# Attention stage of a decoder layer: fox heads before the compressed unit, value products on both column halves, scaling on GpSimd

### What does this kernel compute?

```python
def masked_softmax(s, mask):
    p = jax.nn.softmax(jnp.where(mask, s, NEG_INF), axis=-1)
    return jnp.where(mask, p, 0.0)
...
        # nsa_attention, 8 heads in 2 key groups, head size 64
        p_cmp = masked_softmax(s, cmp_end[None, :] <= t[:, None])      # 63 compressed blocks
        o_cmp = jnp.einsum('bgrqc,bcgd->bqgrd', p_cmp, vc)
        ...
        o_slc = jnp.einsum('bgrqm,bgqmd->bqgrd', p, vs)                # all 16 blocks: plain causal attention
        ...
        o_win = jnp.einsum('bgrqk,bkgd->bqgrd', p, vw)                 # window of 512
        o = gb[..., 0:1] * o_cmp + gb[..., 1:2] * o_slc + gb[..., 2:3] * o_win
...
        # forgetting_attention, 8 heads, head size 64
        s = s + (cq[..., :, None] - cf[..., None, :])
        p = masked_softmax(s, kpos[None, :] <= t[:, None])
        o = jnp.einsum('bhqk,bkhd->bqhd', p, v)
...
    merged = jax.nn.sigmoid(gm_nsa) * (o_nsa @ w_up_nsa) + jax.nn.sigmoid(gm_fox) * (o_fox @ w_up_fox)
    return merged @ w_o
```

### What does the change do?

The order of the units becomes fox 0 to 7, compressed, slc, win. TensorE does own_chunk(5), the last of the query and gate projections, behind the scores of units 0 to 2 instead of ahead of those of unit 1. Value products of one head go by turns, by the parity of the key tile, to the two halves of the output partitions, so each head ends as two partial sums; ScalarE copies the one half over (heads_moved), VectorE adds (heads_joined), once behind the fox heads and once at the end. GpSimd does all scaling by the reciprocals but the compressed unit's, VectorE makes the low halves of all key stacks. The conversion of seven half pieces of the up projections' weights goes to units 10 to 16 (high, ScalarE) and one unit later each (low, VectorE); before, four halves stood at units 8 to 11, high and low in the same unit, and three at unit 20. The sigmoid of the last gate chunk is done behind the last exponential.

```diff
@@ -221,18 +221,28 @@
 CHUNK_BANK = (6, 7, 3, 4, 6, 7)
 
 
-ATT = [("cmp", None)] + [(kind, h) for kind in ("fox", "slc", "win") for h in range(HEADS)]
+ATT = [("fox", h) for h in range(HEADS)] + [("cmp", None)] + [(kind, h) for kind in ("slc", "win") for h in range(HEADS)]
 ATT_N = len(ATT)
+CMP_U = HEADS
 WIN_FROM = NT - 512 // P - 1
 FIRST_TILE = {"cmp": 0, "fox": 0, "slc": 0, "win": WIN_FROM}
 BLOCKS = {"cmp": HEADS // 2, "fox": NT, "slc": NT, "win": NT - WIN_FROM}
-FOX_DONE = 1 + HEADS
-INVERSES = 4
-FOX_OUT = FOX_DONE + 3
-AHEAD_AT = 20
-UP_HALF_AT = {8: (0, 0), 9: (0, 1), 10: (1, 0), 11: (1, 1)}
-STACKS_BY_VECTOR = 3
-Q_SPLIT_AT = (2, 3, 4, 5)
+FOX_DONE = HEADS
+FOX_SPLIT = FOX_DONE + 2
+UP_HIGH_AT = {FOX_DONE + 2 + n: divmod(n, 2) for n in range(7)}
+UP_LOW_AT = {u + 1: e for u, e in UP_HIGH_AT.items()}
+Q_SPLIT_AT = (1, 2, 3, 4)
+
+
+def column_of(u):
+
+    return slice(HEADS + u - (u > CMP_U), HEADS + u - (u > CMP_U) + 1)
+
+
+def soft_units(u):
+
+    return u - (u > CMP_U)
+
...
+        o_part, o_sum = (f_tile(45)[:, c:c + HALF].rearrange("p (n t) -> p n t", n=4) for c in (0, HALF))
...
+        o_heads = ps_flat[:, 6 * HALF:8 * HALF].rearrange("p (h t) -> p h t", h=HEADS)
...
-                    act.activation(sg[c // 2 - 1][:, halves(c % 2)], bank, ACT.Sigmoid).then_inc(p_["own_taken"], 1)
+                    gate = sg[c // 2 - 1][:, halves(c % 2)]
+                    if c == OWN_CHUNKS - 1:
+                        act.copy(gate, bank).then_inc(p_["own_taken"], 1)
+                    else:
+                        act.activation(gate, bank, ACT.Sigmoid).then_inc(p_["own_taken"], 1)
...
-            own_taken(5)
...
+            def heads_moved(n):
+
+                act.wait_ge(p_["pv"], (ATT_N, FOX_DONE)[n])
+                if n == 0:
+                    act.wait_ge(p_["o_dve"], 1)
+                for own, other, odd in ((slice(0, HD), slice(HD, P), 0), (slice(HD, P), slice(0, HD), 1)):
+                    act.copy(o_part[own], o_heads[other, odd::2]).then_inc(p_["o_moved"], 1)
+
             def heads_high(n):
 
-                act.wait_ge(p_["pv"], (ATT_N, FOX_DONE)[n])
-                act.copy(o_t[0][:, 4 * n:4 * n + 4, :], ps[:, 7 - n].rearrange("p (n t) -> p n t", n=4)).then_inc(p_["o_act"], 1)
+                act.wait_ge(p_["o_joined"], 4 - 2 * n)
+                act.copy(o_t[0][:, 4 * n:4 * n + 4, :], o_sum).then_inc(p_["o_act"], 1)
...
             stack_high(2)
             exp(0)
+            stack_high(3)
             exp(1)
-            stack_high(3)
+            own_taken(5)
+            stack_high(4)
             exp(2)
             for u in range(ATT_N):
                 transposed(u)
                 if u + 5 in STACK_FOR:
                     stack_high(STACK_FOR[u + 5])
+                if u in UP_HIGH_AT:
+                    i, half = UP_HIGH_AT[u]
+                    weight_high(UP_AT + i, (half,))
+                if u in Q_SPLIT_AT:
+                    query_high(Q_SPLIT_AT.index(u))
+                elif u == FOX_SPLIT:
+                    heads_high(1)
                 if u + 3 < ATT_N:
                     exp(u + 3)
-                if u in Q_SPLIT_AT:
-                    query_high(Q_SPLIT_AT.index(u))
-                elif u == FOX_OUT:
-                    heads_high(1)
-                elif u in UP_HALF_AT:
-                    i, half = UP_HALF_AT[u]
-                    weight_high(UP_AT + i, (half,))
-                elif u == AHEAD_AT:
-                    weight_high(UP_AT + 2)
-                    weight_high(UP_AT + 3, (0,))
+                if u == FOX_DONE:
+                    heads_moved(1)
+            last_gate = sg[1][:, halves(1)]
+            act.wait_ge(p_["own_taken"], OWN_CHUNKS + 1)
+            act.activation(last_gate, last_gate, ACT.Sigmoid).then_inc(p_["own_taken"], 1)
+            heads_moved(0)
             heads_high(0)
...
-            def group_scaled(u):
+            def probabilities_scaled(u):
 
                 kind, h = ATT[u]
-                col, b = slice(HEADS - 1 + u, HEADS + u), 3 * h + (1 if kind == "slc" else 2)
                 row = prob[u % len(prob)][:, 0:BLOCKS[kind] * P]
...
+                pool.wait_ge(p_["inv"], soft_units(u) + 1)
+                if kind == "fox":
+                    pool.tensor_scalar(row, row, rinv[:, column_of(u)], None, ALU.mult).then_inc(p_["scaled"], 1)
+                    return
+                b = 3 * h + (1 if kind == "slc" else 2)
+                pool.tensor_scalar(row, row, rinv[:, column_of(u)], gate_s[:, b:b + 1], ALU.mult, ALU.mult).then_inc(p_["scaled"], 1)
+
+            pool.wait_ge(p_["own_taken"], 3)
+            for u in range(ATT_N):
+                if u != CMP_U:
+                    probabilities_scaled(u)
 
...
-            def scaled(u):
-
-                kind, h = ATT[u]
...
-                if kind == "fox":
-
-                    dve.tensor_scalar(row, row, rinv[:, col], None, ALU.mult).then_inc(p_["scaled"], 1)
...
+            def inverse(u):
+
                 dve.wait_ge(p_["exp"], u + 1)
-                col = slice(0, HEADS) if kind == "cmp" else slice(HEADS - 1 + u, HEADS + u)
...
+                if u == CMP_U:
+                    compressed_scaled(u)
+                else:
+                    dve.reciprocal(rinv[:, column_of(u)], rowsum[:, column_of(u)]).then_inc(p_["inv"], 1)
+
...
+            def heads_joined(n):
+
+                dve.wait_ge(p_["o_moved"], 4 - 2 * n)
+                for own, odd in ((slice(0, HD), 0), (slice(HD, P), 1)):
+                    dve.tensor_tensor(o_sum[own], o_heads[own, odd::2], o_part[own], ALU.add).then_inc(p_["o_joined"], 1)
 
             def heads_low(n):
 
                 dve.wait_ge(p_["o_act"], 2 - n)
-                dve.tensor_tensor(o_t[1][:, 4 * n:4 * n + 4, :], ps[:, 7 - n].rearrange("p (n t) -> p n t", n=4),
-                                  o_t[0][:, 4 * n:4 * n + 4, :].bitcast(F32), ALU.subtract).then_inc(p_["o_dve"], 1)
+                dve.tensor_tensor(o_t[1][:, 4 * n:4 * n + 4, :], o_sum, o_t[0][:, 4 * n:4 * n + 4, :].bitcast(F32), ALU.subtract).then_inc(p_["o_dve"], 1)
 
...
 
+            stack_low(2)
             row_max(0)
+            stack_low(3)
             row_max(1)
-            scaled(0)
-            stack_low(2)
+            inverse(0)
             row_max(2)
-            scaled(1)
+            inverse(1)
             for u in range(ATT_N):
-                if u > 0:
+                if u != CMP_U:
                     transposed(u)
+                if u + 4 in STACK_FOR:
+                    stack_low(STACK_FOR[u + 4])
+                if u in UP_LOW_AT:
+                    i, half = UP_LOW_AT[u]
+                    weight_low(UP_AT + i, (half,))
                 if u + 3 < ATT_N:
                     row_max(u + 3)
                 if u + 2 < ATT_N:
-                    scaled(u + 2)
+                    inverse(u + 2)
                 if u in Q_SPLIT_AT:
                     query_low(Q_SPLIT_AT.index(u))
-                elif u == FOX_OUT:
+                elif u == FOX_DONE:
+                    heads_joined(1)
+                elif u == FOX_SPLIT:
                     heads_low(1)
-                elif u in UP_HALF_AT:
-                    i, half = UP_HALF_AT[u]
-                    weight_low(UP_AT + i, (half,))
-                elif u == AHEAD_AT:
-                    weight_low(UP_AT + 2)
-                    weight_low(UP_AT + 3, (0,))
+            heads_joined(0)
             heads_low(0)
 
+            dve.wait_ge(p_["own_taken"], OWN_CHUNKS + 2)
             dve.wait_ge(p_["own_taken"], OWN_CHUNKS + 1)
             for h in range(NH):
                 if h == 1:
...
                 if u == 0:
                     pe.wait_ge(p_["cf"], 1)
+                    pe.wait_ge(p_["fox_rows"], 2)
+                    pe.wait_ge(p_["mask"], 11)
+                    pe.wait_ge(p_["q_turned"], 1)
+                    pe.wait_ge(p_["own_taken"], 3)
+                elif u == 1:
                     pe.wait_ge(p_["cmp_out"], 4)
-                    pe.wait_ge(p_["mask"], 7)
-                    pe.wait_ge(p_["q_turned"], 1)
+                    pe.wait_ge(p_["own_taken"], 4)
+                else:
+
+                    pe.wait_ge(p_["max"], u - 1)
...
             def values_unit(u):
                 kind, h = ATT[u]
                 pe.wait_ge(p_["ev_act"], u + 1)
-                if u > 0:
-                    pe.wait_ge(p_["ev_dve"], u)
+                pe.wait_ge(p_["ev_dve"], u + 1 if u < CMP_U else u)
                 if u == 0:
                     pe.wait_ge(p_["own_taken"], OWN_CHUNKS + 1)
 
                 pt = prob_t[u % 2]
 
-                def out(head, bank):
-                    return ps[head % 2 * HD:(head % 2 + 1) * HD, bank, head // 2 * P:(head // 2 + 1) * P]
+                def out(head, side):
+                    return ps[side * HD:(side + 1) * HD, 6 + head // 4, head % 4 * P:(head % 4 + 1) * P]
 
                 if kind == "cmp":
```

(83 more changed lines are left out.)

8 lines of the change are left out of this document (removed).

### Where does the old version spend its time?

One profiled execution on the slowest core, in us unless ns is written; L12 is line 12 of the kernel. 1 busy time (PEld: TensorE's weight loads), 2 busy tenths in 40 slices (PEclk: granted clock), 3 DMA queues, 4 the chain that ended last, 5 costly groups with the idle time before them and its releaser, 6 DMA issues. The chain is left out here.

```text
span 1143.5 us, 13777 instructions; the slowest of 8 cores (1126.1 to 1143.5 us)
## 1 busy us (share of the span) xinstructions
PE 1091.6 (95%) x5166; PEld 911.3 (80%) x5166; DVE 812.2 (71%) x1168; ACT 496.2 (43%) x751; POOL 104.4 (9%) x91
## 2 busy tenths in 40 slices
PE   5799999999999999999999999999999888889997
PEld 5687788888888888877888888889987577768886
DVE  4798968888888884688887866500468965587885
ACT  4454433323332333333345453311067755566663
POOL 0100000000000000000002132650000423100000
PEclk8899999999999999999999999999999899978887
DMA  8820647665756553986556622320777110399950
GB/s 265 261 75 1 221 160 259 196 222 181 259 196 217 184 186 112 306 237 206 153 186 205 199 71 68 111 66 1 221 255 260 39 37 2 124 322 305 324 194 18
DMA packets 64305, 197.36 MB, mean 173 GB/s; under 512 B 6640, under 2 KB 7920, under 8 KB 57200
## 3 DMA queue, kind: packets, MB, share of 16 engines
q1 hardware_dynamic: 64240, 196.49, 53.5%
HBM read 173.14 MB, written 21.23 MB: 170 GB/s over the span
## 5 line engine op out<-in xcount | busy, mean ns | idle before, releaser
L2291 PE MATMUL ps<-r_main,r_z 128*128 128x512 f32 x616 | 241.9, 393 | 8.1 <-DVE r_main L1510 5.9
L2292 PE MATMUL ps<-r_main,r_z 128*128 128x512 f32 x616 | 240.8, 391 | 0.0
L2293 PE MATMUL ps<-r_main,r_z 128*128 128x512 f32 x616 | 240.7, 391 | 0.0
L839 ACT CAST r_z<-f_main 128x512 fp32r<-128x512 f32 x127 | 77.7, 620 | 172.6 <-PE ps L2293 137.2
L2291 PEld LDWEIGHTS ps<-r_main,r_z 128*128 128x128 f32 x616 | 116.3, 189 | 35.4 <-DVE r_main L1510 7.6
L1957 DVE TENSOR_TENSOR tile_float32r<-tile_float,tile_float32r 128x1024 fp32r<-128x1024 f32 x106 | 125.6, 1232 | 23.2 <-ACT tile_float32r L1119 23.1
L2293 PEld LDWEIGHTS ps<-r_main,r_z 128*128 128x128 f32 x616 | 116.4, 189 | 24.3
L2292 PEld LDWEIGHTS ps<-r_main,r_z 128*128 128x128 f32 x616 | 116.4, 189 | 24.0
L1119 ACT CAST tile_float32r<-tile_float 128x1024 fp32r<-128x1024 f32 x106 | 104.5, 1046 | 39.8 <-DMA tile_float<-in_w_tail 18.7
L2396 PE MATMUL ps<-r_main 128*128 128x512 f32 x308 | 120.5, 391 | 1.0 <-DVE r_main L1759 1.0
L2398 PE MATMUL ps<-r_main 128*128 128x512 f32 x308 | 119.9, 389 | 0.0
(11 more groups left out here) (284 smaller groups left out, 1881.8 us busy)
## 6 DMA issues: line engine op xcount, KB each, us to landing
tile_float<-in_w_tail SPq DMA_DIRECT2D x53, 1024.0 KB, 7.3
f_main<-in_ada SPq DMA_DIRECT2D x56, 512.0 KB, 8.9
act_d<-f_main SPq DMA_DIRECT2D x77, 256.0 KB, 3.1
f_main<-act_d SPq DMA_DIRECT2D x35, 512.0 KB, 5.8
f_main<-in_wg SPq DMA_DIRECT2D x10, 1024.0 KB, 7.8
f_main<-in_wu SPq DMA_DIRECT2D x10, 1024.0 KB, 7.3
f_w<-in_wo SPq DMA_DIRECT2D x20, 512.0 KB, 4.7
f_r<-in_ada SPq DMA_DIRECT2D x16, 512.0 KB, 15.1
```

The source lines that it names most:

```text
L839: act.copy(prod_hi_t[SLOTS[g]], source_of(g)).then_inc(s["wh"], 1)
L2291: pe.matmul(out, wh, hi, start=start, stop=False, skip_group_check=True)
L2292: pe.matmul(out, wh, lo, start=False, stop=False, skip_group_check=True)
L2293: return pe.matmul(out, wl, hi, start=False, stop=stop, skip_group_check=True)
```

### How fast was the old version?

| | before |
|---|---|
| median of the runs | 1133.98 us (1133.88 to 1134.33) |
| the profiled execution's span, slowest core (core 1) | 1143.5 us (all cores 1126.1 to 1143.5) |
| PE busy (matmul) | 1091.6 us, 95% |
| PEld busy (weight load) | 911.3 us, 80% |
| DVE busy (VectorE) | 812.2 us, 71% |
| ACT busy (ScalarE) | 496.2 us, 43% |
| POOL busy (GpSimd) | 104.4 us, 9% |

### Did it help?

Run time went down by 1.1%.

| | before | changed |
|---|---|---|
| median of the runs | 1134.15 us (1133.88 to 1135.54) | 1121.28 us (1120.10 to 1121.85) |
| ratio | | 0.9887 (0.9873 to 0.9900) |
| the profiled execution's span, slowest core | 1143.5 us | 1118.3 us |
| PE busy | 1091.6 us | 1062.3 us |
| DVE busy | 812.2 us | 814.6 us |

The change took off 12.9 us, where 16 were forecast.

What follows compares the result with a forecast made beforehand. TensorE was taken as nearly the limit in attention: 16.8 us from the halves and some 8 us of waits make 25 us, less 5 to 6 kept by VectorE and 3 to 4 for joins, net 16: 1118 us, range 1111 to 1127.

Steps and rivals of the forecast that it cites:

- about 9 had been taken off: Attention: deductions from the 25 us gain, VectorE as the new limit keeping 5 to 6 us, two joins 3 to 4.
- the two halves work side by side and save 0.8 us a full head, 16.8 us of TensorE time in all: Attention values: changing half at every product saves 0.8 us in sixteen fox and slc heads, about 0.5 in eight window heads.
- some 8 us of TensorE's waits go: Attention transposes: of 12.4 us waiting for VectorE, later low parts and a projection chunk behind first scores remove some 8.
- VectorE takes over as the limit and keeps 5 to 6 us: Attention units: VectorE at 3.4 to 4.0 us exceeds a TensorE unit of about 3, so 5 to 6 us stay.
- the joins 3 to 4: Two joins of partial sums, copy, add and split in a row, cost 3 to 4 us.
- guess of one common limit for a unit: Attention: VectorE at 3.4 to 4.0 us per unit takes over as limit from TensorE's about 3.
- the 3.4 to 4.0 of the forecast: VectorE's estimated time per attention unit in us, with a 1.22 us row maximum per head and a low part in most units.
- GpSimd's scaling, 1.20 us a head, has a unit of slack: Attention heads: GpSimd's scaling by the reciprocals takes 1.20 us a head and has a unit of slack.
- 2.8 us of waiting go at the start, with the compressed unit's scaling: Start of attention: transposes waited 2.8 us for the compressed unit's scaling, part of the 12.4 us of waits for VectorE.
- The strongest way to the other side, a serial loop of 5.3 us in every unit: Attention: GpSimd's longer scaling chain and stack lows before row maxima make units serial, about 1142 us; chance of slower 0.06.

### Why was the forecast right in size, and where its sum was off?

The forecast was 16 us less (1118, 1111 to 1127); measured 12.9 us less (1134.15 to 1121.28 us, ratio 0.9887). Direction and range held, but the sum was off by 3 us: of the TensorE time that the halves save, 12.4 us were kept where about 9 had been taken off, and behind that stand GpSimd's scaling, priced by a row of another form, and a start that got no shorter.

All stretches below run from the start of VectorE's second subtraction for the forget rows, just ahead of attention, to the first projection product behind the last values, as medians of the cores inside one execution.

**The main cause.** The gain has two parts. With each head's value products put back on one half of the output partitions, and all else of the change kept, the attention stretch took 103.6 us, against 111.55 in the kernel before and 98.64 in the changed one. So the moved work (weights' low parts, stacks, scaling, order of units, with the joins) is worth 7.9 us net and the turns between the halves 5.0 us more on top of it; the turns alone in the kernel before were not run. Inside the 7.9, the largest piece that was measured by itself is the weights' low parts: the kernel before with nothing changed but four of these, one unit later, gained 5.9 us of the same stretch (111.55 to 105.61) and took 0.9960 of the time of the kernel before. The pieces don't simply add, but by parts of the stretch the selected heads are 5.3 us shorter with the halves undone and the window heads 3.8 us (one window unit that carried three weight pieces took 5.5 us and takes 2.6 in that run), while the way to the first selected head is 1.1 us longer.

**That the two halves work side by side and save 0.8 us a full head, 16.8 us of TensorE time in all: right.** The stretch from a full head's first value instruction to the next transposes went from 1.89 to 1.02 us, and from 1.24 to 0.80 in a window head: 16 times 0.87 and 8 times 0.44 are 17.4 us. This was read from the trace before, where the compressed unit's products already changed half every second time and took 1.09 us. The Trainium skill, TensorEngine Tiling (Array Packing), section Key Properties, has it that different tiles can load weights and multiply in parallel, and the table of its section Theoretical Speedup has up to 2 for two tiles; 1.89 to 1.02 is 1.85, so the trace agrees.

**That some 8 us of TensorE's waits go: right in sum.** With each head on one half the stretch was 7.9 us shorter than in the kernel before, and the transposes' waits were down from 12.4 to 1.0 us (core 3), while new ones came ahead of the first scores (3.9 and 1.1 us) and for the first join (1.5). It came in part from other places than named: 5.3 us in the selected heads as forecast, 3.8 in the window heads, which the forecast didn't name, and nothing at the start.

**That VectorE takes over as the limit and keeps 5 to 6 us, and the joins 3 to 4: right for VectorE in six heads, mis-sized as a sum.** 17.4 us of TensorE time brought 5.0 us, so 12.4 were kept, and not 9. The weak step of the forecast is the guess of one common limit for a unit, where each group of heads has its own.

In the selected heads the halves brought nothing on the whole: 30.6 us for eight heads with the halves in turns and 30.6 with each head on one half. But the last six went from 22.2 us, with TensorE busy all the time, to 20.4 us (20.9 on two cores), with VectorE busy for 20.06 of them on core 5. There VectorE and ScalarE also convert weights, and VectorE needs 3.3 us a head, just under the 3.4 to 4.0 of the forecast; it keeps 3.4 of the 5.2 us that the halves save in these six. The first two heads went the other way, from 8.4 to 10.2 us. The compressed unit's values wait there for the first join, 2.6 us (1.5 with each head on one half), and on six of the eight cores the granted clock was 0.83 over these two heads, with TensorE at its lower level behind the wait; on the two others it stayed at 1.00, and the two heads took 9.5 us. The join is dear only this once. In the fox heads 3.1 us of the 7.0 that the halves save came through; what holds them back in the main is GpSimd, as told below. What kept 2.5 us of the 4.4 saved between the first window head's transposes and the end was not taken apart.

With the even key tiles first and then the odd ones, a head's values took 1.52 us in place of 1.02, and the whole stretch grew by 0.45 us only; with all key tiles but one on one half they took 1.67 us, and it grew by 1.7 to 1.9. So somewhere above 1.5 us TensorE starts to be the limit, and below that most of the time is slack. TensorE's waits in the changed kernel, core 5:

```profile
PE ps L2538 <- POOL tile_float L1444: 5.1, 7, 1.2
...
PE ps L2605 <- ACT tile_float L1226: 3.9, 1, 3.9
...
PE ps L2538 <- ACT tile_float L1246: 2.8, 2, 1.7
PE ps L2642 <- DVE tile_float L2125: 2.6, 1, 2.6
...
PE ps L2538 <- POOL tile_float L1447: 1.7, 3, 0.7
...
PE ps L2605 <- DVE negmax L2086: 1.3, 1, 1.3
```

(Engine, waiting line, releasing line: us in all, times, longest. L2538 are the transposes, L2605 scores, L2642 the compressed unit's values.) The first and largest is the next point.

**That GpSimd's scaling, 1.20 us a head, has a unit of slack: wrong in the fox heads.** There it took 3.06 us, since the call there has one multiplication and the row it was priced by has two. Written as two multiplications, the second by ones, it took 1.43 us, TensorE's waits for it fell from 3.3 to 5.1 us, by the core, to 0.7, and the stretch fell from 98.64 to 96.04 us. So 2.6 us of the stretch is this form of the instruction.

**That 2.8 us of waiting go at the start, with the compressed unit's scaling: missed.** That wait is gone, but the first fox transposes come at 17.2 us and not at 16.6, and the compressed unit is still to come. Now the first scores wait 3.9 us for ScalarE's rows of the forget gate; and with the chunk of projections put into that hole the wait only moved to GpSimd's output, since the reciprocal stood in VectorE's order behind the low part of a key stack. With chunk and reciprocal both moved, the stretch ended 1.35 us earlier than in the changed kernel. TensorE's idle time at the start also costs clock, differently on each core: in the changed kernel the first fox transposes came at 17.0 us of the stretch on four cores, which ended at 98.2 to 98.8 us, and at 18.9 to 19.0 on three, which ended at 100.3 to 100.4 (one core lay between). With the chunk of projections in the hole all eight cores had them at 17.3. Busy time and granted clock (behind the bracket counts, 1.00 is 2.4 GHz, 0.50 is 1.2) of cores 5 and 4 of the changed kernel:

```profile
core 5: us, PE busy (x) PEld busy (x) DVE busy (x) ACT busy (x) POOL busy (x), PEclk, DMA share, GB/s
...
878.00:882.00 4.00, 0.18 (x1) 0.21 (x2) 3.94 (x5) 3.58 (x5) 0.00 (x0) 0.73 0.94 326
882.00:886.00 4.00, 4.00 (x10) 2.25 (x11) 2.24 (x3) 3.80 (x5) 0.00 (x0) 0.50 0.33 137
886.00:890.00 4.00, 2.68 (x11) 1.27 (x10) 2.34 (x3) 1.57 (x3) 0.00 (x0) 0.91 0.00 0
```

```profile
core 4: us, PE busy (x) PEld busy (x) DVE busy (x) ACT busy (x) POOL busy (x), PEclk, DMA share, GB/s
...
882.00:886.00 4.00, 2.95 (x9) 1.31 (x7) 2.45 (x3) 1.45 (x3) 0.00 (x0) 0.50 0.00 0
886.00:890.00 4.00, 4.00 (x11) 2.84 (x10) 2.82 (x5) 1.42 (x3) 0.09 (x1) 0.50 0.00 0
890.00:896.00 6.00, 6.00 (x29) 4.89 (x28) 1.11 (x4) 1.89 (x4) 5.59 (x2) 0.89 0.48 160
```

Both cores had stood idle for 3.9 us just before their first scores, which began at 881.8 us on core 5 and at 878.2 on core 4. By the distances between its products core 5 was back at 2.4 GHz about 5 us behind that, core 4 about 13 us; that is the 2 us between them.

**The strongest way to the other side, a serial loop of 5.3 us in every unit: did not come.** Fox heads took 2.8 to 4.6 us each.

What stays open: that VectorE sets the pace of the last six selected heads is read from its busy time, and no run took work off it there; and what the join would cost with a shorter wait was not run.

### What carries over to other kernels?

Making the busiest engine faster pays only down to the next engine's pace: price a unit for each engine, and count of a saving only what lies above the second one (here 5.0 of 17.4 us). That second one can differ from stage to stage, as it did here: GpSimd in the fox heads, the join and then VectorE in the selected heads. Look for loops first: a piece of side work whose two halves sit in the same unit on two engines cost 1.4 us a unit, and putting the second half one unit later in four units was worth 5.9 us by itself. And price an instruction by a row of just that form, not by its neighbour's; in an engine's fixed order, put the one short instruction that others wait for ahead of long ones that must wait themselves.

### What did the hardware show that was not expected?

- GpSimd's scaling of 128x1024 fp32 by one scalar operand with one operation took 3.06 us, with two operations 1.20 to 1.26 us where the second is a gate and 1.43 us where it is a column of ones (eight heads, all cores). The Trainium skill, GPSIMD Engine Reference, section 4.1 Engine selection, calls elementwise work with one tensor input roughly line-rate; the form with two operations agrees (1.20 us, beside VectorE's 1.22 us for its row maximum over the same size), the form with one does not, and the measurement decides. The form with two operations also reads a second operand (a gate or a column of ones); which of the two makes it faster was not told apart.
- The order of changes of half matters, not only that both are used. Sixteen instructions took to the next transposes 1.89 us on one half, 1.67 with one key tile (issued last) on the other half, 1.52 with one half after the other, 1.09 with a change every second product (the compressed unit's) and 1.02 with one at every product.
- The same wait did not cost the same clock on every core. Behind a wait of 2.6 us for the first join the granted clock of two selected heads was 0.83 on six cores and 1.00 on two, and behind an idle time of 3.9 us two cores took about 5 and about 13 us back to 2.4 GHz.
